# Decode compression: the paged cache rows and the first-layer weights split into fp32r high and remainder, with the rows loaded in halves

## The chip, the cores and the metric

The kernel runs on one core of a Trainium2 chip. The metric is the device time of one execution in microseconds (us), less is better. Times below are from the profiler's trace of one execution and from three timed runs. In the rows, PE is the matmul engine (PEld its weight loads), DVE the vector engine, ACT the scalar engine, POOL the general one, SP the engine that issues most DMAs; "q" behind a name is that engine's instruction queue.

## The reference, cut to what matters

The program is one layer of a sparse-attention decoder, for one prompt of 1024 tokens and 8 decode sequences with 2048 cached tokens each. The part at hand is the compression of keys and values. A cached sequence is 128 halves of 16 rows; each block is two neighbouring halves. For keys and values apart (index c), both heads (k):

```python
halves = kv[:, :n_half * CMP_STRIDE].reshape(B, n_half, CMP_STRIDE, 2, N_KV_HEADS, HEAD_DIM)
w1h = w1.reshape(2, 2, CMP_STRIDE, HEAD_DIM, CMP_HIDDEN)
h_lo = jnp.einsum('bnschd,csdf->bnchf', halves + posh[0][:, :, None, :], w1h[:, 0])
h_hi = jnp.einsum('bnschd,csdf->bnchf', halves + posh[1][:, :, None, :], w1h[:, 1])
hid = jax.nn.silu(h_lo[:, :-1] + h_hi[:, 1:])
return jnp.einsum('bnchf,cfd->bnchd', hid, w2)
```

The cached rows come from a pool of pages of 128 tokens through a page table: 16 pages for each sequence.

## The kernel before

The kernel is a chain of phases, each a block of five hand-written engine programs with a barrier at its end. The phase at hand is `compress`, called once for the prompt and once for the cache. It follows `norm_recurrent`, which loads the weights, and is followed by the prompt's attention.

For the cache, a sequence is worked in four units u = 2c + f (keys or values c, half f of the 256 hidden features). A unit is 16 fp32 matmuls (l = 0, 1 of the two halves of a block, s = 0..7 pairs of rows), each with 128 x 128 stationary weights from `m.w1` and 256 moving columns from `cache_rows`. ACT copies the l = 1 product out of PSUM (L1116), DVE adds it, shifted, to the l = 0 product (L1099), ACT applies silu (L1120). After the units, PE multiplies by the second layer (`blocks`, L1055 for keys and L1058 for values) and ACT keeps the result (L1124, L1127). The first unit of the next sequence is placed ahead of `blocks(n, 1)`.

`cache_rows` has two slots, one for each of two sequences in turn. SP loads a sequence as 16 DMAs of one page each (128 KB: 128 partitions by 1 KB), with the page's number read from the table in SBUF just ahead of each DMA (`value_load`, L997). Sequence 0 is loaded during the prompt's phase, sequence 1 at the start of the cache's phase, and from sequence 2 on SP waits (L999) until the four units that read the slot are done:

```python
page = sp.value_load(m.table[0:1, bass.ds(b * PAGES + p, 1)], min_val=0, max_val=POOL - 1)
if freed is not None:
    sp.wait_ge(product_done, freed)
sp.dma_start(m.cache_rows[:, s, bass.ds(p, 1)]...
```

The loop over the pages is a hardware loop with three pages in its body, behind a first page by itself.

fp32r is the format that the kernel's dense products use already: `SplitWeights` (L294, L304, L312 to L314) makes a high part on ACT by a copy into fp32r and a remainder on DVE by a subtraction, and replaces one fp32 product by three fp32r ones (high by high, high by low, low by high).

Of the kernel before, what the change touches and what calls it, by code (L numbers as in the profile page):

```python
# [16 lines left out]
ACT = mybir.ActivationFunctionType  # L17
# [5 lines left out]
P = 128  # L23
# [924 lines left out]
def compress(nc, m, prompt):  # L948
# [4 lines left out]
    with ExitStack() as stack:  # L953
        sem = phase(nc, stack)
        n_half = SEQ // HALF if prompt else PAGES * PAGE // HALF
        per_page = n_half if prompt else PAGE // HALF
        pages = n_half // per_page
        tag = "prompt" if prompt else "cache"
        width = KVH * n_half

        def sb(name, shape):
            return stack.enter_context(nc.sbuf_tensor(f"{tag}_{name}", shape, F32))

        if prompt:
            rows = m.v_hg[:].rearrange("p i f -> p (i f)")[:, 0:PAIRS * 2 * width].rearrange(
                "p (s c k n) -> p s c k n", s=PAIRS, c=2, k=KVH)
        else:
            rows = m.cache_rows
# [3 lines left out]
        row_halves, page_in = m.row_halves, m.page_in  # L972
# [7 lines left out]
        blocks_kept = sem("kv_blocks_kept")  # L980
        zeroed = sem("high_half_zeroed")
        block = stack.enter_context(nc.Block())
        w1 = m.w1[:]
        UNITS = 4

        def over_sequences(engine, work):
            if prompt:
                work(0, 0)
            else:
                with engine.Fori(0, DEC // 2) as i:  # L990
                    for s in range(2):
                        work(i * 2 + s, s)

        @block.sync
        def _(sp):
            def load_page(b, p, s, freed=None):
                page = sp.value_load(m.table[0:1, bass.ds(b * PAGES + p, 1)], min_val=0, max_val=POOL - 1)  # L997
                if freed is not None:
                    sp.wait_ge(product_done, freed)  # L999
                sp.dma_start(m.cache_rows[:, s, bass.ds(p, 1)].rearrange("p a s c k n -> p a (s c k n)"),  # L1000
                             m.dram["cache_cmp"][bass.ds(page, 1)].rearrange("a p f -> p a f")).then_inc(page_in[s], 16)


            first = 0 if prompt else 1
            with sp.Fori(0, PAGES) as p:
                load_page(first, p, first)
            if not prompt:
                with sp.Fori(1, DEC // 2) as i:
                    for s in range(2):
                        load_page(i * 2 + s, 0, s, freed=(i * 2 + (s - 1)) * UNITS)  # L1010
                        with sp.Fori(0, (PAGES - 1) // 3) as p:
                            for k in range(1, 4):
                                load_page(i * 2 + s, p * 3 + k, s)

        @block.tensor
        def _(pe):
            if prompt:
                pe.wait_ge(m.weights_in, 2 * 16)
                for l in range(2):
                    pe.wait_ge(m.w1_in[l], 16)  # L1020
                pe.wait_ge(m.halves_in, 4 * 16)
                for c in range(2):
                    for k in range(KVH):
                        for s in range(PAIRS):
                            last = nc.tensor.transpose(m.bank[2 * c + k][:, s * n_half:(s + 1) * n_half],
                                                       row_halves[:, 2 * c + k, 2 * s:2 * s + 2].rearrange("n s d -> n (s d)"),
                                                       m.identity[0:n_half, 0:n_half])
                        last.then_inc(turned, 1)
                pe.wait_ge(rows_kept, 4)

            def unit(n, slot, u):

                c, f = u // 2, u % 2
                if u == 0 and not prompt:
                    pe.wait_ge(page_in[slot], (n - slot + 2) * (8 * PAGES))
                for l in range(2):
                    for s in range(PAIRS):
                        if prompt:
                            out = m.bank[u][:, l * 256:l * 256 + width]
                            moving = rows[:, s, c]  # L1040
                        else:
                            out = m.bank[u][:, l * 256:l * 256 + width].rearrange("p (a x) -> p a x", a=pages)
                            moving = rows[:, slot, :, s, c].rearrange("p a k n -> p a (k n)")
                        last = nc.tensor.matmul(out, w1[:, c, l, s, f * P:(f + 1) * P], moving,  # L1044
                                                start=s == 0, stop=s == PAIRS - 1)
                last.then_inc(product_done, 1)

# [14 lines left out]
            def rest(n, slot, following):  # L1062

                for u in range(1, UNITS):
                    unit(n, slot, u)
                blocks(n, 0)
                if following:
                    unit(n + 1, 1 - slot, 0)
                blocks(n, 1)

            unit(0, 0, 0)
            if prompt:
                rest(0, 0, False)
            else:
                with pe.Fori(0, DEC // 2 - 1) as i:
                    rest(i * 2, 0, True)
                    rest(i * 2 + 1, 1, True)
                rest(DEC - 2, 0, True)
                rest(DEC - 1, 1, False)

        @block.vector
        def _(dve):
            nc.vector.memset(high[:], 0.0).then_inc(zeroed, 1)
            if prompt:
                nc.vector.memset(m.kc_prompt[:], 0.0).then_inc(zeroed, 1)
                nc.vector.memset(m.vc_prompt[:], 0.0).then_inc(zeroed, 1)
            if prompt:
                for c in range(2):
                    for k in range(KVH):
                        dve.wait_ge(turned, 2 * c + k + 1)  # L1090
                        nc.vector.tensor_copy(rows[:, :, c, k],
                                              m.bank[2 * c + k][:].rearrange("p (s n) -> p s n", s=PAIRS)).then_inc(rows_kept, 1)

            def work(n, slot):
                for u in range(UNITS):
                    dve.wait_ge(high_kept, n * UNITS + u + 1)
                    for k in range(KVH):
                        low = m.bank[u][:, 0:width].rearrange("p (a k n) -> p a k n", a=pages, k=KVH)[:, :, k]
                        last = nc.vector.tensor_tensor(  # L1099
                            before[:, u % 2, k].rearrange("p (a n) -> p a n", a=pages), low,  # L1100
                            high[:, k, 1:n_half + 1].rearrange("p (a n) -> p a n", a=pages), ALU.add)
                    last.then_inc(sum_ready, 1)

            over_sequences(dve, work)

        @block.scalar
        def _(act):
            act.sem_inc(blocks_kept, 2)
            act.wait_ge(zeroed, 3 if prompt else 1)

            def work(n, slot):
                for u in range(UNITS):
                    act.wait_ge(product_done, n * UNITS + u + 1)
                    for k in range(KVH):
                        part = m.bank[u][:, 256:256 + width].rearrange("p (a k n) -> p a k n", a=pages, k=KVH)[:, :, k]
                        last = nc.scalar.activation(high[:, k, 0:n_half].rearrange("p (a n) -> p a n", a=pages), part,  # L1116
                                                    ACT.Copy)
                    last.then_inc(high_kept, 1)
                    act.wait_ge(sum_ready, n * UNITS + u + 1)
                    nc.scalar.activation(hidden[:, u // 2, u % 2], before[:, u % 2], ACT.Silu,  # L1120
                                         bias=m.hidden_bias[:, u:u + 1]).then_inc(hidden_ready, 1)
                act.wait_ge(blocks_done, n * 2 + 1)
                target = m.kc_prompt[:, 0:n_half] if prompt else m.kc_cache[:, bass.ds(n, 1)].rearrange("p a n -> p (a n)")
                nc.scalar.activation(target, m.bank[4][:, 0:n_half], ACT.Copy).then_inc(blocks_kept, 1)  # L1124
                act.wait_ge(blocks_done, n * 2 + 2)
                target = m.vc_prompt[0:n_half] if prompt else m.vc_cache[:, bass.ds(n, 1)].rearrange("p a n -> p (a n)")
                nc.scalar.activation(target, m.bank[5][0:n_half, 0:P], ACT.Copy).then_inc(blocks_kept, 1)  # L1127

            over_sequences(act, work)
# [1088 lines left out]
def mixers(nc, m, d, start):  # L2218

    with ExitStack() as stack:  # L2220
        def sb(name, shape, dtype=F32):
            return stack.enter_context(nc.sbuf_tensor(name, shape, dtype))

        m.v_hg = sb("v_hg", [P, 9, 512])
# [189 lines left out]
```

## Time and profile before

| what | value |
|---|---|
| three timed runs, median | 2477.52 us (2473.1 to 2479.47) |
| profiled execution, first to last instruction (span) | 2478.7 us |
| PE busy over the span | 2172.4 us |
| decode compression, first matmul to last instruction | 597.36 to 834.24 us |
| mean granted clock of PE over the span | 0.938 |

The profiled execution has no other time of its own than its span; it lies inside the range of the three runs, 1.2 us above their median. Busy times are shares of the span by engine; matmuls overlap one another, so that their busy times say less than the distance from one start to the next.

### The profile page before, as it was taken

Reading aid. Unit: us, or ns where it says so; the run is one execution under the profiler, and the core shown is the slowest. Engines: PE = TensorE matmul, PEld = TensorE weight load, DVE = VectorE, ACT = ScalarE, POOL = GpSimd, SP = SyncE. Lnnn points to the kernel's source line nnn. Section 1 sums busy time; section 2 is a strip of 40 time slices with the busy share of each in tenths; the row PEclk is TensorE's granted clock in tenths of the full one; section 3 lists DMA queues with packets and bytes.
Section 4 is the critical chain, followed back from the end, with each engine's and each line's share of the span. In section 5 each row is a group of like instructions: output and inputs, shape, how many; then the busy total and the mean of one; then the engine's idle time right before and its main releaser. Section 6 shows DMA issues by size and latency. Waiting matters only on the chain. (4 is left out here: it accounts for less than half of the span.)

```text
span 2478.7 us, 37491 instructions
## 1 busy us (share of the span) xinstructions
PE 2172.4 (88%) x12893; PEld 1950.7 (79%) x12893; DVE 1048.0 (42%) x2463; ACT 608.3 (25%) x1332; POOL 47.2 (2%) x81
## 2 busy tenths in 40 slices
PE   4988989877999687896878769999999999999985
PEld 3976878667888576744766569999999999999885
DVE  6215733132000287847877235433223322334645
ACT  4213401201111133312323313322012210212442
POOL 2000000000000000000000000000000000000000
PEclk9988999888999799997989879999999999999998
DMA  3010031243222011011110131111111111111112
GB/s 107 33 34 1 1 93 47 107 137 76 71 68 68 22 49 50 6 56 35 50 37 16 36 120 45 48 42 43 51 43 43 50 43 34 51 47 39 49 42 79
DMA packets 97655, 128.10 MB, mean 52 GB/s; under 512 B 14073, under 2 KB 77586, under 8 KB 96738
## 3 DMA queue, kind: packets, MB, share of 16 engines
q1 hardware_dynamic: 88978, 118.65, 15.2%
q10 hardware_dynamic: 8592, 8.42, 1.0%
q8 instruction: 40, 0.66, 0.1%
q14 instruction: 45, 0.37, 0.0%
HBM read 117.79 MB, written 13.44 MB: 53 GB/s over the span
## 5 line engine op out<-in xcount | busy, mean ns | idle before, releaser
L312 PE MATMUL banks<-normed_high,dense_high 128*128 128x344 f32 x1248 | 401.9, 322 | 18.5 <-DVE ple_result L2108 11.2
L313 PE MATMUL banks<-normed_low,dense_high 128*128 128x344 f32 x1248 | 399.4, 320 | 0.0
L314 PE MATMUL banks<-normed_high,dense_low 128*128 128x344 f32 x1248 | 399.4, 320 | 0.0
L312 PE MATMUL banks<-xn_high,dense_high 128*128 128x344 f32 x720 | 234.4, 326 | 34.7 <-DVE dense_low L304 26.6
L312 PEld LDWEIGHTS banks<-normed_high,dense_high 128*128 128x128 f32 x1248 | 235.4, 189 | 21.6 <-DVE ple_result L2108 13.2
L313 PEld LDWEIGHTS banks<-normed_low,dense_high 128*128 128x128 f32 x1248 | 235.3, 189 | 0.3 <-issue 0.2
L314 PEld LDWEIGHTS banks<-normed_high,dense_low 128*128 128x128 f32 x1248 | 235.3, 189 | 0.0
L313 PE MATMUL banks<-xn_low,dense_high 128*128 128x344 f32 x720 | 233.1, 324 | 0.0
L314 PE MATMUL banks<-xn_high,dense_low 128*128 128x344 f32 x720 | 232.8, 323 | 0.0
L294 ACT ACTIVATE dense_high<-dense_raw 128x1024 fp32r<-128x1024 f32 (+1 forms) x92 | 90.3, 981 | 553.6 <-PE banks L314 498.5
L1044 PE MATMUL banks<-cache_rows,compress_w 128*128 128x256 f32 x1024 | 224.0, 380 | 1.5 <-DMA cache_rows<-in_cache_cmp 1.5
L1044 PEld LDWEIGHTS banks<-cache_rows,compress_w 128*128 128x128 f32 x1024 | 193.4, 190 | 27.3 <-DMA cache_rows<-in_cache_cmp 1.7
L312 PEld LDWEIGHTS banks<-xn_high,dense_high 128*128 128x128 f32 x720 | 138.3, 192 | 35.6 <-issue 26.6
L2000 DVE TENSOR_TENSOR h<-banks,h 128x344 f32 (+1 forms) x96 | 49.5, 515 | 212.1 <-PE banks L314 212.0
L314 PEld LDWEIGHTS banks<-xn_high,dense_low 128*128 128x128 f32 x720 | 138.3, 192 | 0.0
L313 PEld LDWEIGHTS banks<-xn_low,dense_high 128*128 128x128 f32 x720 | 138.0, 192 | 0.0
L304 DVE TENSOR_TENSOR dense_low<-dense_raw,dense_high 128x1024 fp32r<-128x1024 f32 (+1 forms) x92 | 104.1, 1133 | 63.2 <-ACT dense_high L294 62.9
L1327 ACT ACTIVATE probs<-banks,exp_bias 128x640 f32<-128x640 f32 (+7 forms) x128 | 89.1, 696 | 129.6 <-DVE exp_bias L1385 129.6
L1099 DVE TENSOR_TENSOR cache_hidden_before<-banks,cache_high_half 128x128 f32<-128x128 f32 x64 | 15.6, 286 | 219.7 <-ACT cache_high_half L1116 219.7
L1272 PE MATMUL banks<-identity_sb,probs 128*128 128x128 f32 x592 | 89.3, 280 | 21.3 <-POOL probs L1346 21.3
L1257 PE MATMUL banks<-k_slc_t,query_pair 128*128 128x512 f32 (+2 forms) x192 | 76.1, 507 | 34.4 <-DVE gate_pair L1425 34.4
L1285 PEld LDWEIGHTS banks<-kv_a,probs_turned 128*128 128x128 f32 x576 | 71.5, 192 | 42.8 <-ACTq L1338 25.7
(351 smaller groups left out, 3546.2 us busy)
## 6 DMA issues: line engine op xcount, KB each, us to landing
dense_raw<-in_w_gate_up SPq DMA_DIRECT2D x44, 512.0 KB, 3.4
cache_rows<-in_cache_cmp SPq DMA_DIRECT2D x128, 128.0 KB, 2.0
dense_raw<-in_w_down SPq DMA_DIRECT2D x16, 512.0 KB, 3.5
x_chunk<-in_x SPq DMA_DIRECT2D x8, 516.0 KB, 3.7
h<-in_x ACTq DMA_DIRECT2D x1, 4128.0 KB, 13.6
out_y<-result SPq DMA_DIRECT2D x8, 516.0 KB, 3.0
recurrent_raw<-in_w_feature SPq DMA_DIRECT2D x8, 512.0 KB, 3.5
query_raw<-in_w_feature SPq DMA_DIRECT2D x8, 512.0 KB, 3.8
```

The source lines that it names most:

```text
L294: self.nc.scalar.activation(self.high[:, s, 0:n], self.raw[:, s, 0:n], ACT.Copy).then_inc(self.high_ready[s], 1)
L304: self.nc.vector.tensor_tensor(self.low[:, s, 0:n], self.raw[:, s, 0:n], self.high[:, s, 0:n].bitcast(F32), ALU.subtract).then_inc(self.re ...
L312: self.nc.tensor.matmul(out, self.high[:, s, k], high[:, k, cols(g)], start=k == 0, stop=False)
L313: self.nc.tensor.matmul(out, self.high[:, s, k], low[:, k, cols(g)], start=False, stop=False)
L314: last = self.nc.tensor.matmul(out, self.low[:, s, k], high[:, k, cols(g)], start=False, stop=k == n - 1)
L1044: last = nc.tensor.matmul(out, w1[:, c, l, s, f * P:(f + 1) * P], moving, start=s == 0, stop=s == PAIRS - 1)
L1099: last = nc.vector.tensor_tensor(before[:, u % 2, k].rearrange("p (a n) -> p a n", a=pages), low, high[:, k, 1:n_half + 1].rearrange("p (a ...
L1257: last = nc.tensor.matmul(pair[:, a:b], lhs, keys[:, first * P + a:first * P + b], start=True, stop=True)
L1272: last = nc.tensor.transpose(m.turn_bank[t // 4][:, (t % 4) * P:(t % 4) * P + P], probs[:, n % 2, t * P:(t + 1) * P], m.identity[:])
L1285: last = nc.tensor.matmul(o[:, 0:P], probs_t[:, n % 2, t], v[:, first + t, at:at + P], start=t == 0, stop=t == tiles - 1)
L1327: nc.scalar.activation(probs[:, n % 2, 0:w], m.pair[n % 2][:, 0:w], ACT.Exp, scale=SCALE, bias=bias[:, n % 2, 0:1], accum_out=total[:, n % ...
L2000: nc.vector.tensor_tensor(h, m.bank[3 * s + g][:, 0:G], h, ALU.add).then_inc(banks_free[s], 1)
```

## The change

The function `compress` becomes two, `compress_prompt` and `compress_cache`. The prompt's products stay in fp32. For the cache:

- The pages are laid out in DRAM with keys and values apart, and a page is loaded as two DMAs of 64 KB (128 partitions by 512 bytes), all keys of a sequence first, then all values. `cache_rows` holds one sequence, as two halves c = 0 and 1; SP may load half c of sequence n when half c of sequence n - 1 has been split.
- ACT copies a half into fp32r (`cache_high`, L1196, 128 x 2048), DVE subtracts it from the rows (`cache_low`, L1161). PE waits for both. The high rows may be overwritten when the two units of the half before are done.
- The weights are split in the same way: the high part in the prompt's phase (L1056), the remainder partly there (L1049), partly at the start of the cache's phase (L1176).
- Each product becomes three, L1114 to L1116; a unit has 48 matmuls.
- Sequence 0 is loaded, both halves, during the prompt's phase, behind whose end the barrier stands.

```diff
+def load_page_rows(sp, m, n, c, freed=None):
+    def load(p):
+        page = sp.value_load(m.table[0:1, bass.ds(n * PAGES + p, 1)], min_val=0, max_val=POOL - 1)
+        if freed is not None and isinstance(p, int):
+            sp.wait_ge(*freed)
+        sp.dma_start(m.cache_rows[:, c, bass.ds(p, 1)].rearrange("p a s k n -> p (a s k n)"),
+                     m.dram["cache_cmp"][bass.ds(page, 1), c].rearrange("a p f -> p (a f)")).then_inc(m.page_in[c], 16)
+    load(0)
+    with sp.Fori(0, (PAGES - 1) // 3) as p:
+        for k in range(1, 4):
+            load(p * 3 + k)
...
-            first = 0 if prompt else 1
-            with sp.Fori(0, PAGES) as p:
-                load_page(first, p, first)
-            if not prompt:
-                with sp.Fori(1, DEC // 2) as i:
-                    for s in range(2):
-                        load_page(i * 2 + s, 0, s, freed=(i * 2 + (s - 1)) * UNITS)
-                        with sp.Fori(0, (PAGES - 1) // 3) as p:
-                            for k in range(1, 4):
-                                load_page(i * 2 + s, p * 3 + k, s)
+            for c in range(2):
+                load_page_rows(sp, m, 0, c)
...
+            with sp.Fori(1, DEC) as n:
+                for c in range(2):
+                    load_page_rows(sp, m, n, c, (rows_split[c], n))
...
+                        nc.tensor.matmul(out, w_high, rows[0], start=s == 0, stop=False)
+                        nc.tensor.matmul(out, w_high, rows[1], start=False, stop=False)
+                        last = nc.tensor.matmul(out, w_low, rows[0], start=False, stop=s == PAIRS - 1)
...
+            def first_half(n, before):
+                pe.wait_ge(rows_split[0], n + 1)
+                unit(n, 0, 0)
+                if before:
+                    blocks(n - 1, 1)
+                unit(n, 0, 1)
+            def second_half(n):
+                pe.wait_ge(rows_split[1], n + 1)
+                unit(n, 1, 0)
                 blocks(n, 0)
+                unit(n, 1, 1)
...
+            with dve.Fori(0, DEC - 1) as n:
+                split_low(n, 1)
+                sums(n, 0)
+                split_low(n + 1, 0)
+                sums(n, 1)
...
+            def split_high(n, c, freed=None):
+                act.wait_ge(m.page_in[c], n * (16 * PAGES) + 16 * PAGES)
+                if freed is not None:
+                    act.wait_ge(product_done, freed)
+                nc.scalar.activation(high[:, c], m.cache_rows[:, c], ACT.Copy).then_inc(rows_high[c], 1)
...
+            with act.Fori(1, DEC - 1) as n:
+                split_high(n, 1, n * UNITS)
+                keep_values(n - 1)
+                evacuate(n, 0)
+                split_high(n + 1, 0, n * UNITS + 2)
+                keep_keys(n)
+                evacuate(n, 1)
...
-    a["cache_cmp"] = np.ascontiguousarray(cache.transpose(0, 3, 6, 2, 4, 5, 1)).reshape(POOL, P, 256)
+    a["cache_cmp"] = np.ascontiguousarray(cache.transpose(0, 4, 3, 6, 2, 5, 1)).reshape(POOL, 2, P, P)
```

SP's program before, in the cache's phase: the first page of a sequence, with the wait for the slot, and the start of the loop's body (ISA rows compute an address or check the page's number, TENSOR_LOAD reads the table).

```order
L997 TENSOR_LOAD table
L997 ISA x2
L999 ISA
L1000 ISA [waits half_products_done]
L1000 DMA cache_rows<-in_cache_cmp 128x256
L1011 UNCONDITIONAL_BRANCH
L1011 ISA
```

The same place in the changed kernel, with the turn from the keys' half to the values' half (the loop's end, then the first page of values).

```order
L951 ISA
L951 TENSOR_LOAD table
L951 ISA x2
L954 ISA
L954 DMA cache_rows<-in_cache_cmp 128x128
L958 REGISTER_ALU
L958 COMPARE_AND_BRANCH
L951 TENSOR_LOAD table
L951 ISA x2
L954 ISA [waits cache_rows_split1]
```

Each DMA still has its own table read, check and address in front of it; a DMA carries half as much, and a sequence has 32 of them where it had 16.

In the values' half the loop's body has one instruction more for each page:

```order
L951 TENSOR_LOAD table
L951 ISA x2
L954 ISA
L954 REGISTER_ALU
L954 DMA cache_rows<-in_cache_cmp 128x128
```

PE's program before, at the start of the cache's phase, where it waits for the pages themselves:

```order
L1044 MATMUL banks<-cache_rows,compress_w_2782 128x256 [waits compress_page_in0]
L1044 MATMUL banks<-cache_rows,compress_w_2782 128x256 x15
L1044 MATMUL banks<-cache_rows,compress_w_2782 128x256 x48
L1055 MATMUL banks<-cache_hidden,w_k 128x128 [waits kv_blocks_kept]
L1055 MATMUL banks<-cache_hidden,w_k 128x128 x3
```

PE's program in the changed kernel, where the values' half of sequence 0 begins behind the last products of its keys' half:

```order
L1114 MATMUL banks<-cache_high,compress_w_high 128x256
L1115 MATMUL banks<-cache_low,compress_w_high 128x256
L1116 MATMUL banks<-cache_high,compress_w_low 128x256
L1114 MATMUL banks<-cache_high,compress_w_high 128x256 [waits cache_rows_split1,compress_w1_split]
L1115 MATMUL banks<-cache_low,compress_w_high 128x256
```

PE waits twice in a sequence now, once for each half, and both waits stand behind SP, ACT and DVE in turn.

## Rows read from the trace of the kernel before

**Rows 1.** The page's head and part 1: busy us, share, instructions.
```profile
span 2478.7 us, 37491 instructions
PE 2172.4 (88%) x12893; PEld 1950.7 (79%) x12893; DVE 1048.0 (42%) x2463; ACT 608.3 (25%) x1332; POOL 47.2 (2%) x81
```

**Rows 2.** Costliest groups: count, busy us, mean ns, idle before and releaser.
```profile
L1044 PE MATMUL banks<-cache_rows,compress_w 128*128 128x256 f32 x1024 | 224.0, 380 | 1.5 <-DMA cache_rows<-in_cache_cmp 1.5
```

**Rows 3.** Busy time of the cache's phase by engine (length, busy, counts, clock, DMA).
```profile
597.36:834.24 236.88, 235.78 (x1152) 209.01 (x1152) 15.62 (x64) 33.66 (x112) 0.00 (x0) 1.00 0.21 62
```

**Rows 4.** Timeline of one sequence on PE: start, us, line, count.
```profile
633.73 20.94 PE L1044 MATMUL banks<-cache_rows,compress_w 128*128 128x256 f32 x96
...
655.39 7.07 PE L1044 MATMUL banks<-cache_rows,compress_w 128*128 128x256 f32 x32
...
663.14 2.16 PE L1044 MATMUL banks<-cache_rows,compress_w 128*128 128x256 f32 x9
```

**Rows 5.** SP's waits, 560 to 835 us: total, times, longest.
```profile
SPq L1000 <- PE banks L1044: 39.9, 6, 7.3
```

**Rows 6.** SP's timeline, 625 to 647 us.
```profile
625.43 21.00 SPq L1000 DMA_DIRECT2D cache_rows<-in_cache_cmp  x16
```

**Rows 7.** SP's timeline, 654 to 676 us, the sequence behind it.
```profile
654.84 21.14 SPq L1000 DMA_DIRECT2D cache_rows<-in_cache_cmp  x16
```

**Rows 8.** SP's waits, 645 to 656 us.
```profile
SPq L1000 <- PE banks L1044: 7.3, 1, 7.3
```

**Rows 9.** Instructions of lines 1000, 997 and 1011: ns min/median/max.
```profile
L1000 SPq DMA_DIRECT2D cache_rows<-in_cache_cmp x128: 342/343/368, 573.0 to 793.3; - x128
...
L997 SPq TENSOR_LOAD <-table x128: 262/268/496, 571.9 to 792.6; - x128
...
L1011 SPq ALU_OP  x30: 37/37/41, 629.8 to 793.7; - x30
```

**Rows 10.** SP's timeline, 912 to 997 us: pages of the selected keys.
```profile
912.24 84.95 SPq L1173 DMA_DIRECT2D page_slot<-in_slc_k  x64
```

**Rows 11.** DMA issues: count, KB each, median us to landing.
```profile
cache_rows<-in_cache_cmp SPq DMA_DIRECT2D x128, 128.0 KB, 2.0
...
page_slot<-in_slc_k SPq DMA_DIRECT2D x64, 64.0 KB, 1.8
```

**Rows 12.** Busy time by engine in a dense stretch of fp32r products.
```profile
1750.00:1800.00 50.00, 50.00 (x320) 50.00 (x320) 11.62 (x17) 4.24 (x4) 0.00 (x0) 1.00 0.14 45
```

**Rows 13.** PE's timeline: fp32r products of 280 columns, six apart.
```profile
524.74 0.29 PE L530 MATMUL banks<-kv_low,xn_high 128*128 128x280 f32 x1
...
525.51 0.29 PE L530 MATMUL banks<-kv_low,xn_high 128*128 128x280 f32 x1
```

**Rows 14.** Groups by shape: the dense weights' split on DVE and ACT.
```profile
L304 DVE TENSOR_TENSOR dense_low<-dense_raw,dense_high 128x1024 fp32r<-128x1024 f32 x76 | 93.1, 1226 | 59.6 <-ACT dense_high L294 59.6
L294 ACT ACTIVATE dense_high<-dense_raw 128x1024 fp32r<-128x1024 f32 x76 | 80.3, 1057 | 503.6 <-PE banks L314 451.9 <-SPq L271 31.1 <-DMA dense_raw<-in_w_out 20.5
```

**Rows 15.** SP's timeline, 572 to 597 us, the prompt's phase.
```profile
572.99 22.55 SPq L1000 DMA_DIRECT2D cache_rows<-in_cache_cmp  x16
```

**Rows 16.** Timeline at the end of the prompt's phase.
```profile
595.87 0.27 ACT L1127 ACTIVATE vc_prompt<-banks 64x128 f32<-64x128 f32 x1 [0.66 <-PE banks L1058]
596.53 0.27 DVE L1083 MEMSET cache_high_half<- 128x258 f32 x1 [1.86 <-PEq L953]
...
597.36 0.92 PE L1044 MATMUL banks<-cache_rows,compress_w 128*128 128x256 f32 x3 [1.53 <-DMA cache_rows<-in_cache_cmp]
```

**Rows 17.** Timeline at the end of the cache's phase.
```profile
831.18 0.45 ACT L1116 ACTIVATE cache_high_half<-banks 128x128 f32<-128x128 f32 x2 [5.40 <-PE banks L1044]
...
833.96 0.28 ACT L1127 ACTIVATE vc_cache<-banks 128x128 f32 x1 [1.11 <-PE banks L1058]
```

**Rows 18.** Stretches around a long idle time of PE (columns as in rows 3).
```profile
308.60:312.80 4.20, 0.22 (x3) 0.00 (x0) 0.39 (x2) 0.60 (x1) 0.00 (x0) 1.00 0.24 69
312.80:318.80 6.00, 0.00 (x0) 0.00 (x0) 2.48 (x4) 2.11 (x2) 0.00 (x0) 0.50 0.61 212
318.80:323.10 4.30, 4.25 (x17) 3.37 (x17) 0.79 (x5) 0.00 (x0) 0.00 (x0) 0.50 0.98 302
```

More of the change, by code:

```diff
@@ L945, with compress_prompt @@
 HID = 256
-def compress(nc, m, prompt):
+def load_page_rows(sp, m, n, c, freed=None):
[9 more added lines that the diff above has]
+            load(p * 3 + k)
+def compress_prompt(nc, m):
     with ExitStack() as stack:
         sem = phase(nc, stack)
[L955 to L958, printed above, removed]
+        n_half = SEQ // HALF
         width = KVH * n_half
         def sb(name, shape):
[L962 to L968, printed above, removed]
+            return stack.enter_context(nc.sbuf_tensor(f"prompt_{name}", shape, F32))
+        rows = m.v_hg[:].rearrange("p i f -> p (i f)")[:, 0:PAIRS * 2 * width].rearrange(
+            "p (s c k n) -> p s c k n", s=PAIRS, c=2, k=KVH)
         high = sb("high_half", [P, KVH, n_half + 1])
@@ L979, in compress @@
         blocks_done = sem("kv_blocks_done")
-        blocks_kept = sem("kv_blocks_kept")
         zeroed = sem("high_half_zeroed")
+        weights_high = sem("compress_w1_high_ready")
         block = stack.enter_context(nc.Block())
-        w1 = m.w1[:]
         UNITS = 4
[L986 to L990, printed above, removed]
-                    for s in range(2):
-                        work(i * 2 + s, s)
@@ L994, in _ @@
         @block.sync
         def _(sp):
[L996 to L1001, printed above, removed]
@@ L1015, in _ @@
         @block.tensor
         def _(pe):
[L1017 to L1029, printed above, removed]
@@ L1031, in unit @@
-            def unit(n, slot, u):
+            pe.wait_ge(m.weights_in, 2 * 16)
+            for l in range(2):
+                pe.wait_ge(m.w1_in[l], 16)
+            pe.wait_ge(m.halves_in, 4 * 16)
+            for c in range(2):
+                for k in range(KVH):
+                    for s in range(PAIRS):
+                        last = nc.tensor.transpose(m.bank[2 * c + k][:, s * n_half:(s + 1) * n_half],
+                                                   m.row_halves[:, 2 * c + k, 2 * s:2 * s + 2].rearrange("n s d -> n (s d)"),
+                                                   m.identity[0:n_half, 0:n_half])
+                    last.then_inc(turned, 1)
@@ L1033, in unit @@
+            pe.wait_ge(rows_kept, 4)
+            for u in range(UNITS):
                 c, f = u // 2, u % 2
-                if u == 0 and not prompt:
-                    pe.wait_ge(page_in[slot], (n - slot + 2) * (8 * PAGES))
                 for l in range(2):
                     for s in range(PAIRS):
[L1038 to L1044, printed above, removed]
+                        last = nc.tensor.matmul(m.bank[u][:, l * 256:l * 256 + width],
+                                                m.w1[:, c, l, s, f * P:(f + 1) * P], rows[:, s, c],
@@ L1045, in unit @@
                                                 start=s == 0, stop=s == PAIRS - 1)
                 last.then_inc(product_done, 1)
+            for c in range(2):
+                pe.wait_ge(hidden_ready, 2 * (c + 1))
+                for k in range(KVH):
+                    for f in range(2):
+                        if c == 0:
+                            last = nc.tensor.matmul(m.bank[4][:, 0:n_half], m.w2_k[:, f, k], hidden[:, 0, f, k],
+                                                    start=k == 0 and f == 0, stop=k == 1 and f == 1)
+                        else:
+                            last = nc.tensor.matmul(m.bank[5][0:n_half, k * HEAD:(k + 1) * HEAD],
+                                                    hidden[:, 1, f, k], m.w2_v[:, f], start=f == 0, stop=f == 1)
+                last.then_inc(blocks_done, 1)
@@ new lines, in _ @@
+        @block.vector
+        def _(dve):
+            nc.vector.memset(high[:], 0.0).then_inc(zeroed, 1)
+            nc.vector.memset(m.kc_prompt[:], 0.0).then_inc(zeroed, 1)
+            nc.vector.memset(m.vc_prompt[:], 0.0).then_inc(zeroed, 1)
+            for c in range(2):
+                for k in range(KVH):
+                    dve.wait_ge(turned, 2 * c + k + 1)
+                    nc.vector.tensor_copy(rows[:, :, c, k],
+                                          m.bank[2 * c + k][:].rearrange("p (s n) -> p s n", s=PAIRS)).then_inc(rows_kept, 1)
+            for u in range(UNITS):
+                dve.wait_ge(high_kept, u + 1)
+                nc.vector.tensor_tensor(before[:, u % 2], m.bank[u][:, 0:width].rearrange("p (k n) -> p k n", k=KVH),
+                                        high[:, :, 1:n_half + 1], ALU.add).then_inc(sum_ready, 1)
+            dve.wait_ge(product_done, UNITS)
+            for l in range(2):
+                dve.wait_ge(weights_high, l + 1)
+                nc.vector.tensor_tensor(m.w1_low[:, 0, l], m.w1[:, 0, l], m.w1_high[:, 0, l].bitcast(F32), ALU.subtract)
@@ new lines, in _ @@
+        @block.scalar
+        def _(act):
+            act.wait_ge(zeroed, 3)
+            for c in range(2):
+                for l in range(2):
+                    nc.scalar.activation(m.w1_high[:, c, l], m.w1[:, c, l], ACT.Copy).then_inc(weights_high, 1)
+            for u in range(UNITS):
+                act.wait_ge(product_done, u + 1)
+                part = m.bank[u][:, 256:256 + width].rearrange("p (k n) -> p k n", k=KVH)
+                nc.scalar.activation(high[:, :, 0:n_half], part, ACT.Copy).then_inc(high_kept, 1)
+                act.wait_ge(sum_ready, u + 1)
+                nc.scalar.activation(hidden[:, u // 2, u % 2], before[:, u % 2], ACT.Silu,
+                                     bias=m.hidden_bias[:, u:u + 1]).then_inc(hidden_ready, 1)
+            act.wait_ge(blocks_done, 1)
+            nc.scalar.activation(m.kc_prompt[:, 0:n_half], m.bank[4][:, 0:n_half], ACT.Copy)
+            act.wait_ge(blocks_done, 2)
+            nc.scalar.activation(m.vc_prompt[0:n_half], m.bank[5][0:n_half, 0:P], ACT.Copy)
@@ new lines, in compress_cache, with sb, _, unit @@
+def compress_cache(nc, m):
+    with ExitStack() as stack:
+        sem = phase(nc, stack)
+        n_half = PAGES * PAGE // HALF
+        width = KVH * n_half
+        UNITS = 4
+        def sb(name, shape):
+            return stack.enter_context(nc.sbuf_tensor(f"cache_{name}", shape, F32))
+        over_high = sb("high_half", [P, KVH, n_half + 1])
+        before = sb("hidden_before", [P, 2, KVH, n_half])
+        hidden = sb("hidden", [P, 2, 2, KVH, n_half])
+        rows_high = [sem(f"cache_rows_high{c}") for c in range(2)]
+        rows_split = [sem(f"cache_rows_split{c}") for c in range(2)]
+        product_done = sem("cache_products_done")
+        over_kept = sem("cache_over_kept")
+        sum_ready = sem("cache_sum_ready")
+        hidden_ready = sem("cache_hidden_ready")
+        blocks_done = sem("cache_blocks_done")
+        blocks_kept = sem("cache_blocks_kept")
+        zeroed = sem("cache_high_half_zeroed")
+        weights_split = sem("compress_w1_split")
+        block = stack.enter_context(nc.Block())
+        high, low = m.cache_high, m.cache_low
+        @block.sync
+        def _(sp):
+            with sp.Fori(1, DEC) as n:
+                for c in range(2):
+                    load_page_rows(sp, m, n, c, (rows_split[c], n))
+        @block.tensor
+        def _(pe):
+            def unit(n, c, f):
+                for l in range(2):
+                    out = m.bank[2 * c + f][:, l * 256:l * 256 + width].rearrange("p (a x) -> p a x", a=PAGES)
+                    for s in range(PAIRS):
+                        rows = [part[:, c, :, s].rearrange("p a k n -> p a (k n)") for part in (high, low)]
+                        w_high, w_low = (w[:, c, l, s, f * P:(f + 1) * P] for w in (m.w1_high, m.w1_low))
+                        nc.tensor.matmul(out, w_high, rows[0], start=s == 0, stop=False)
+                        nc.tensor.matmul(out, w_high, rows[1], start=False, stop=False)
+                        last = nc.tensor.matmul(out, w_low, rows[0], start=False, stop=s == PAIRS - 1)
+                last.then_inc(product_done, 1)
+                return last
@@ L1081, in _ @@
+            def second_half(n):
+                pe.wait_ge(rows_split[1], n + 1)
+                unit(n, 1, 0)
+                blocks(n, 0)
+                unit(n, 1, 1)
+            first_half(0, False)
+            pe.wait_ge(weights_split, 2)
+            second_half(0)
+            with pe.Fori(1, DEC) as n:
+                first_half(n, True)
+                second_half(n)
+            blocks(DEC - 1, 1)
         @block.vector
         def _(dve):
-            nc.vector.memset(high[:], 0.0).then_inc(zeroed, 1)
@@ L1094, in work, with split_low @@
[L1094 to L1098, printed above, removed]
+            nc.vector.memset(over_high[:], 0.0).then_inc(zeroed, 1)
+            def split_low(n, c):
+                dve.wait_ge(rows_high[c], n + 1)
+                nc.vector.tensor_tensor(low[:, c], m.cache_rows[:, c], high[:, c].bitcast(F32),
+                                        ALU.subtract).then_inc(rows_split[c], 1)
@@ L1099, in work, with sums @@
+            def sums(n, c):
+                for f in range(2):
+                    dve.wait_ge(over_kept, n * UNITS + (2 * c + f + 1))
+                    for k in range(KVH):
+                        part = m.bank[2 * c + f][:, 0:width].rearrange("p (a k n) -> p a k n", a=PAGES, k=KVH)[:, :, k]
                         last = nc.vector.tensor_tensor(
-                            before[:, u % 2, k].rearrange("p (a n) -> p a n", a=pages), low,
-                            high[:, k, 1:n_half + 1].rearrange("p (a n) -> p a n", a=pages), ALU.add)
+                            before[:, f, k].rearrange("p (a n) -> p a n", a=PAGES), part,
+                            over_high[:, k, 1:n_half + 1].rearrange("p (a n) -> p a n", a=PAGES), ALU.add)
@@ L1108, in _ @@
             act.sem_inc(blocks_kept, 2)
[L1109 to L1113, printed above, removed]
+            act.wait_ge(zeroed, 1)
+            def split_high(n, c, freed=None):
[3 more added lines that the diff above has]
+                nc.scalar.activation(high[:, c], m.cache_rows[:, c], ACT.Copy).then_inc(rows_high[c], 1)
@@ L1114, in work, with evacuate @@
+            def evacuate(n, c):
+                for f in range(2):
+                    act.wait_ge(product_done, n * UNITS + (2 * c + f + 1))
                     for k in range(KVH):
-                        part = m.bank[u][:, 256:256 + width].rearrange("p (a k n) -> p a k n", a=pages, k=KVH)[:, :, k]
-                        last = nc.scalar.activation(high[:, k, 0:n_half].rearrange("p (a n) -> p a n", a=pages), part,
+                        part = m.bank[2 * c + f][:, 256:256 + width].rearrange("p (a k n) -> p a k n", a=PAGES, k=KVH)[:, :, k]
+                        last = nc.scalar.activation(over_high[:, k, 0:n_half].rearrange("p (a n) -> p a n", a=PAGES), part,
```

88 lines of the change are left out of this document (45 added, 43 removed).

## The prediction

> **What bounds the kernel now.** I read the page's head first: PE is busy 2172 of 2478.7 us [rows 1], so PE paces most of the program. Then the costliest groups: the cache's first-layer products stand there with 1024 records and almost no idle time in front of them [rows 2]. The program has 512 of these matmuls (8 sequences, 4 units, 16 each), so the trace writes an fp32 product as two records. The window over the whole phase shows PE busy 235.78 of 236.88 us at clock 1.00, with DVE at 15.62 and ACT at 33.66 [rows 3]. So this phase is bound by PE and by nothing else.
>
> The timeline of one sequence gives PE's pace. 96 records take 20.94 us [rows 4]; less the last one's length of 0.38 [rows 2], that is 95 distances of 0.216 us, so 0.43 us for an fp32 product. From one sequence's start to the next it is 663.14 - 633.73 = 29.4 us [rows 4].
>
> Last I read SP, which looks idle because issues are not counted as busy. Its waits for a free slot add up to 39.9 us in six waits [rows 5], so the loads have only 6 to 7 us to spare in a sequence. 16 issues take 21.00 us from the first to the end of the last [rows 6]; less the last issue of 0.34 us [rows 9], 20.66 us for 15 distances, 1.38 us each. The next issue of the sequence behind comes at 654.84 [rows 7], 8.75 us after the last start, of which 7.3 are the wait [rows 8]: without it a turn between sequences costs 1.45 us. SP thus needs 22.1 us for 16 issues.
>
> **What the change does to PE.** fp32r products of 344 columns come 320 to 50 us, 0.156 us each [rows 12]; of 280 columns, six distances take 0.77 us, 0.128 each [rows 13]. The line through both gives 0.118 us at 256 columns, an estimate, since no row has that width. A half is 96 such products, 11.3 us, and one `blocks` adds 0.8 us (the 32 records from 655.39 end their distances at 662.3, and the next unit starts at 663.14 [rows 4]): 12.1 us. A sequence would take PE 24 us instead of 29.4. As bounds for the width not shown I take 0.118 below and fp32's distance of 0.216 above; the likelier is the lower one, because the two widths shown lie on one line through nearly zero.
>
> **What it does to SP.** A sequence has 32 issues where it had 16. The question is whether an issue of half the bytes costs half. The rows of line 1000 say what an issue is made of: 0.343 us for the DMA instruction, 0.268 us for reading the table [rows 9], the rest address arithmetic, check and branch, and none of these knows the bytes. The nearest row shows it outright: the attention's pages are 64 KB each [rows 11], read through the same table, and 64 of them take 84.95 us [rows 10], 1.34 us each. So the price stays. Where that row shows an issue at 1.34 us with a landing 1.8 us later [rows 11], the Trainium skill (DMA: Bandwidth & Descriptors, section "Issuing engines are not separate DMA queues") says that the sequencer's time to initiate a DMA is usually small relative to the DMA itself; by that rule the doubled issues would cost nothing and PE would set the pace, which is the third rival below, and rows 10 speak against it.
>
> The keys' half takes 20.66 + 1.45 = 22.1 us. The values' half has one register instruction more in each of 15 issues (the third order listing); it is busy 37 ns [rows 9], and with its fetch I take 0.08 us, 1.2 us a half; the outer loop's turn adds about 0.25 us. That makes 23.55 us, and 45.7 us a sequence. That is nearly twice PE's 24 us. SP becomes the bound: seven sequences are loaded inside the phase.
>
> **The sum.** The starting point is SP's first issue in the prompt's phase at 572.99 [rows 15], which nothing in the change moves.
> - Prompt's phase: 16 issues took 22.55 us [rows 15]. Now there are 32. The sequence number is a constant there, as in rows 10, so I take 1.34 us: 31 x 1.34 + 1.3 for the values' half puts the last issue at 615.8. Before, the last work ended at 596.14 (the ACT row) and the next phase's first instruction came at 596.53 [rows 16]; with the same 0.4 the phase starts at about 616.7. PE's prompt work ends where it did, so PE stands idle for 20 us. The new ACT copies of the weights (four of 128 x 2048) and DVE's two subtractions lie in front of or behind that work and are covered by SP; uncovered they would be some 8 and 5 us.
> - First rows: ACT and DVE split 128 x 2048, taken as twice the 128 x 1024 rows: 2.1 and 2.45 us [rows 14]. With the memset ahead (0.27), SP's first wait ends at 621.7 and its first issue is at 621.8.
> - Stream: seven sequences of 45.67 us, less the last turn of 1.70: last issue at 939.8.
> - Behind it: landing 1.8 [rows 11], ACT 2.1, DVE 2.45 and 0.1 of signals: PE's last half starts at 946.2. It takes 12.1 us.
> - Clock: PE waits about 11 us in front of each half. A 10.3 us idle time shows the granted clock at 0.50 (1.2 GHz) from 312.8 on, and still there for the first 4.3 us of work [rows 18]. Elsewhere this only eats into PE's waiting; in the last half I add 4 us.
> - End: from the last product to the last ACT instruction 3.1 us [rows 17].
>
> This ends at 965.4 instead of 834.24: 131.2 us later. The phases behind are untouched, apart from two semaphores more to clear (0.1 us). 2478.7 + 131.2 = 2609.9 for the profiled execution; the runs' median lies 1.2 us lower, so 2609 us.
>
> Can the new waits add to SP's stream? SP waits for half c of the sequence before to be split. That happens 6 to 7 us after its last issue, while SP is busy for 22 us with the other half, so no wait. ACT's copies queue its evacuations behind a page wait, and PE's `blocks` behind those; this delays the evacuations by up to a half, but the copy of a half waits only for products of a sequence earlier, done some 20 us before. It costs nothing while PE's half (12 us, or 16 with the low clock) fits in 22.
>
> **Rivals.**
> - *PE at half clock becomes the pace.* If the waits kept the granted clock at 0.50 throughout, a product would take 0.236 us and a half 22.7 + 1.2 = 23.9 us, just over SP's 22.8: 16 x 23.9 + 621.7 + 3.1 = 1007, which is 2650 us. For it: rows 18. Against it: at that pace PE hardly idles, and in rows 3 a PE without idle time has clock 1.00.
> - *The width of 256 columns is bad for fp32r.* At 0.216 us a half is 21.4 us, still below SP's; only the last half grows, by 9 us, inside the range. If it ran as full fp32, 0.43 us each, a half is 42 us and PE paces: 16 x 42 + 622 + 3 = 1297, 2940 us. Nothing in the rows speaks for it but that the width isn't shown. This is also the case in which the change does not do what it says.
> - *Not slower: an issue's price falls with its bytes.* At 0.70 us an issue, SP needs 22.4 us a sequence, under PE's 24.2. The prompt's phase ends as before, PE starts at 601, and 8 x 24.2 us plus 3.1 end at 797: 37 us faster, 2440 us. It decides below 0.92 us: 572.99 + 256 issues plus 27 us of start and end meet 834.24 there. Against it: rows 10.
>
> **How the numbers follow.** SP's issues as the bound: 0.87. Half clock: 0.05. Full fp32 price: 0.03. Cheap issues: 0.05. Within the first case the low end is the price of rows 10 for all issues (224 x 0.087 = 19.5 us less), no extra in the prompt's phase and no clock loss: 2584; I take 2582 for the landing and split times, which I rounded up. The high end is the half-clock case, 2650, which also holds the 0.216 bound (2618). A measurement tells 0.3%, some 7 us, from no change; only the cheap issues end on the faster side, and a price near 0.92 us, which no row suggests, would give the same.
>
> **What would show it.** In the changed profile SP should issue without a wait from about 622 to 940 us, 1.34 to 1.5 us apart, and PE should wait some 11 us ahead of each half, for DVE's split, which follows a landing. The cache's phase should start near 617, and end near 965. Products should start 0.118 us apart at clock 1.00. It is wrong if the issues of 64 KB come closer together than 1.3 us, if SP is found waiting for a split in the middle of the phase, or if PE runs through without idle time.

## The result, and the profile after

| | time, median (us) | runs | ratio to before, 95% interval |
|---|---|---|---|
| before | 2478.38 | 2473.1 to 2479.47 | |
| changed | 2605.85 | 2604.19 to 2606.27 | 1.0522 (1.0504 to 1.0539) |

The change makes the kernel slower by 127.5 us. The forecast was 2609 us, in 2582 to 2650.

The page of the changed kernel: its head, part 1, and from part 5 the groups of the phase (busy us, mean ns, idle time in front and what ended it).

```profile
span 2603.7 us, 39640 instructions
PE 2165.6 (83%) x13405; PEld 1968.3 (76%) x13405; DVE 1090.7 (42%) x2479; ACT 642.0 (25%) x1348; POOL 47.1 (2%) x81
...
L1114 PE MATMUL banks<-cache_high,compress_w_high 128*128 128x256 f32 x512 | 163.0, 318 | 133.8 <-DVE cache_low L1161 133.8
...
L1161 DVE TENSOR_TENSOR cache_low<-cache_rows,cache_high 128x2048 fp32r<-128x2048 f32 x16 | 36.7, 2291 | 258.5 <-ACT cache_high L1196 258.5
```

PE's busy time fell a little against [rows 1], and the span grew: PE now stands idle for 133.8 us in front of its products where it had 1.5 [rows 2]. The row blames DVE's subtraction, DVE's row blames ACT's copy. The waits of the phase tell what ACT stood for. The view is who waited for whom, 600 to 965 us on ACT (total, times, longest).

```profile
ACT cache_high L1196 <- DMA cache_rows<-in_cache_cmp: 221.8, 14, 17.3
```

So the chain ends at the DMAs. Whether they were slow or late is told by the issues' row: a landing is as quick as for the other 64 KB pages of [rows 11].

```profile
cache_rows<-in_cache_cmp SPq DMA_DIRECT2D x256, 64.0 KB, 1.7
```

They were late, because SP issued them one behind another. SP's timelines of the prompt's phase (571 to 617 us), of the whole cache's phase (618 to 945), and of three halves in turn: keys (665.2 to 687.2), values (687.3 to 710.5), and the next sequence's keys (710.6 to 732.5):

```profile
571.72 41.84 SPq L954 DMA_DIRECT2D cache_rows<-in_cache_cmp  x32
```

```profile
618.88 320.59 SPq L954 DMA_DIRECT2D cache_rows<-in_cache_cmp  x224
```

```profile
665.34 21.10 SPq L954 DMA_DIRECT2D cache_rows<-in_cache_cmp  x16
```

```profile
687.51 22.37 SPq L954 DMA_DIRECT2D cache_rows<-in_cache_cmp  x16
```

```profile
711.27 21.07 SPq L954 DMA_DIRECT2D cache_rows<-in_cache_cmp  x16
```

224 issues in 320.59 us are 1.43 us each on average; one by one they come 1.28 to 1.82 us apart. SP's waits over the same time (560 to 990 us) hold only one for a split, the first, and it is over before the 320 us begin:

```profile
SPq L954 <- DVE cache_low L1161: 4.0, 1, 4.0
```

In these 320 us SP never waits, and the profile's busy table has no column for it. PE meanwhile works at two clocks. One keys' half by windows (length, PE, PEld, DVE, ACT, POOL busy, granted clock, DMA share, GB/s): the wait, the first and the second part of the work.

```profile
687.00:692.17 5.17, 0.00 (x1) 0.00 (x1) 2.35 (x2) 2.41 (x4) 0.00 (x0) 0.50 0.17 51
692.17:697.20 5.03, 5.03 (x23) 5.03 (x24) 0.83 (x4) 1.35 (x4) 0.00 (x0) 0.50 0.14 40
697.20:706.80 9.60, 9.60 (x82) 9.60 (x81) 0.00 (x0) 0.00 (x0) 0.00 (x0) 1.00 0.17 48
```

The clock that was 1.00 throughout in [rows 3] is at 0.50 (1.2 GHz) at the start of the half, after the idle time. The half takes some 15 us instead of 12, and it does not matter, since the next half's rows are ready only 8 us after its end. The end of the phase, on ACT's timeline, answers to [rows 17]:

```profile
962.73 0.28 ACT L1217 ACTIVATE vc_cache<-banks 128x128 f32<-128x128 f32 x1 [1.20 <-PE banks L1130]
```

From SP's first issue to there it is 963.0 - 571.7 = 391.3 us; before, 834.2 - 573.0 = 261.3. The 130.0 us between them hold the whole loss: the profiled span grew by 125.0 us (2478.7 to 2603.7), as what lies ahead of SP's first issue is 1.3 us shorter and what lies behind the phase 3.8 us, which is within the 6.4 us that the runs of before differ by.

Of the runs below, one_product's profiled execution was a slower one (2633 us), so only SP's stretch is read from it.

### The profile page after: what moved, and what is told of

It is laid out like the page before. It is cut to its first block and busy times, and to the rows that moved or that the text cites. A ratio compares the mean times of both kernels' runs of the same rounds, so it can differ in the third digit from the quotient of the medians.

```text
span 2603.7 us, 39640 instructions
## 1 busy us (share of the span) xinstructions
PE 2165.6 (83%) x13405; PEld 1968.3 (76%) x13405; DVE 1090.7 (42%) x2479; ACT 642.0 (25%) x1348; POOL 47.1 (2%) x81
## 5 line engine op out<-in xcount | busy, mean ns | idle before, releaser
L1114 PE MATMUL banks<-cache_high,compress_w_high 128*128 128x256 f32 x512 | 163.0, 318 | 133.8 <-DVE cache_low L1161 133.8
L312 PE MATMUL banks<-xn_high,dense_high 128*128 128x344 f32 x720 | 234.4, 326 | 33.8 <-DVE dense_low L304 25.6
L1114 PEld LDWEIGHTS banks<-cache_high,compress_w_high 128*128 128x128 f32 x512 | 111.2, 217 | 137.0 <-DVE cache_low L1161 137.0
L1115 PE MATMUL banks<-cache_low,compress_w_high 128*128 128x256 f32 x512 | 158.0, 309 | 0.0
L1116 PE MATMUL banks<-cache_high,compress_w_low 128*128 128x256 f32 x512 | 157.8, 308 | 0.0
L1161 DVE TENSOR_TENSOR cache_low<-cache_rows,cache_high 128x2048 fp32r<-128x2048 f32 x16 | 36.7, 2291 | 258.5 <-ACT cache_high L1196 258.5
L1115 PEld LDWEIGHTS banks<-cache_low,compress_w_high 128*128 128x128 f32 x512 | 111.5, 218 | 0.0
```

Source lines behind the costliest of these rows:

```text
L312: self.nc.tensor.matmul(out, self.high[:, s, k], high[:, k, cols(g)], start=k == 0, stop=False)
L1114: nc.tensor.matmul(out, w_high, rows[0], start=s == 0, stop=False)
L1115: nc.tensor.matmul(out, w_high, rows[1], start=False, stop=False)
L1116: last = nc.tensor.matmul(out, w_low, rows[0], start=False, stop=s == PAIRS - 1)
L1161: nc.vector.tensor_tensor(low[:, c], m.cache_rows[:, c], high[:, c].bitcast(F32), ALU.subtract).then_inc(rows_split[c], 1)
```

## The experiments

Theory A: SP's issues are the bound, and the doubled number of them costs the time. Rival B: the new products, or the clock under them, cost it. Rival C: the bytes do, moved in runs of 512 and not 1024 bytes and in small transfers. Each ratio is to the kernel before, run beside it on the same chip.

### halves_only: the loads alone

```diff
-                sp.dma_start(m.cache_rows[:, s, bass.ds(p, 1)].rearrange("p a s c k n -> p a (s c k n)"),
-                             m.dram["cache_cmp"][bass.ds(page, 1)].rearrange("a p f -> p a f")).then_inc(page_in[s], 16)
+                sp.dma_start(m.cache_rows[:, s, bass.ds(p, 1), h * 4:h * 4 + 4].rearrange("p a s c k n -> p a (s c k n)"),
+                             m.dram["cache_cmp"][bass.ds(page, 1), :, h * P:(h + 1) * P].rearrange("a p f -> p a f")).then_inc(page_in[s], 16)
...
+                        for h in range(2):
+                            load_page(i * 2 + s, 0, s, h, freed=None if h else (i * 2 + (s - 1)) * UNITS)
```

> The fp32 products of before, but each page loaded as two DMAs of 64 KB, each with its own table read (32 issues a sequence). Theory A (SP's issues are the bound): SP issues without a wait for 7 sequences, 45 us each, from about 615 us on; the cache's phase ends near 965 and the time is about 2610 us, as with the whole change. Rival B (the price of the fp32r products or the clock makes the change slow): as before, 2478 us. Rival C (512-byte runs and small transfers are slow in themselves): also slower, but with landings well above 2 us.

Measured: 2612.68 us, ratio 1.0549 (1.0531 to 1.0567). No fp32r product stands in this phase, no split, and still the whole loss is there. Its SP timeline of the cache's phase (614.4 to 945 us) and its row of DMA issues:

```profile
615.54 321.85 SPq L1000 DMA_DIRECT2D cache_rows<-in_cache_cmp  x224
```

```profile
cache_rows<-in_cache_cmp SPq DMA_DIRECT2D x256, 64.0 KB, 1.8
```

224 issues at 1.44 us, the same pace as in the changed kernel, and landings of 1.8 us. B falls; C would want slow landings and doesn't get them.

### whole_pages: the new products alone

```diff
-        sp.dma_start(m.cache_rows[:, c, bass.ds(p, 1)].rearrange("p a s k n -> p (a s k n)"),
-                     m.dram["cache_cmp"][bass.ds(page, 1), c].rearrange("a p f -> p (a f)")).then_inc(m.page_in[c], 16)
+        sp.dma_start(m.cache_rows[:, :, bass.ds(p, 1)].rearrange("p c a s k n -> p c (a s k n)"),
+                     m.dram["cache_cmp"][bass.ds(page, 1)].rearrange("a c p f -> p (a c) f")).then_inc(m.page_in[0], 16)
```

> The changed kernel, but keys and values of a page loaded by one DMA of 128 KB in runs of 512 bytes (16 issues a sequence, same bytes, same number of runs). The one slot is then free only when both halves are split. Theory A: SP needs 22 us for a sequence and then waits some 12 us for the landing, two copies and two subtractions; about 35 us a sequence, the phase ends near 875, time about 2518 us. Rival B: the products are the same, so no gain, 2600 us or more. Rival C: the runs are the same, so about 2600 us.

Measured: 2519.31 us, ratio 1.0192 (1.0145 to 1.0239). Same bytes, runs of the same 512 bytes, half the issues: 87 us of the 127 are back. The rest is the single slot, which SP now has to wait for. SP's waits, 600 to 840 us:

```profile
SPq L954 <- DVE cache_low L1160: 78.9, 7, 11.5
```

Seven waits of 11 us where the changed kernel's 320 us have none. So this version is not held by issues but by the chain landing, copies, subtractions, next load, as the expectation had it.

### one_product: a third of PE's work

```diff
-                        nc.tensor.matmul(out, w_high, rows[0], start=s == 0, stop=False)
-                        nc.tensor.matmul(out, w_high, rows[1], start=False, stop=False)
-                        last = nc.tensor.matmul(out, w_low, rows[0], start=False, stop=s == PAIRS - 1)
+                        last = nc.tensor.matmul(out, w_high, rows[0], start=s == 0, stop=s == PAIRS - 1)
```

> The changed kernel with only the product high by high: the two products with the remainders are left out of the result. PE has a third of the work. Theory A: SP's stream is untouched, only the last half is shorter by 7 to 10 us: about 2597 us. Rival B: the phase shrinks with PE's work, far below 2500 us.

Measured: 2596.82 us, ratio 1.0487 (1.0469 to 1.0504): 9 us from 1024 products less. They took 0.12 us each, so some 125 us of PE's work were removed for 9 us of time. SP's stretch is that of the changed kernel, 320.62 against 320.59 us, so what was saved lies behind SP's last issue, in the last half, where the expectation had 7 to 10 us. SP's timeline, 655 to 976 us:

```profile
655.18 320.62 SPq L954 DMA_DIRECT2D cache_rows<-in_cache_cmp  x224
```

### no_table and no_check: cheaper issues, same DMAs

The first takes the page's number from the loop, so that it leaves the table out and loads other pages than the table names; the second leaves the check of the number against its bounds out.

```diff
-        page = sp.value_load(m.table[0:1, bass.ds(n * PAGES + p, 1)], min_val=0, max_val=POOL - 1)
+        page = n * PAGES + p
```

> The changed kernel, with the page number counted by the loop and not read from the page table, so that other pages are loaded than the table names; bytes, DMAs and products are the same. Theory A: an issue loses the table read, the address behind it and the check, some 0.57 of 1.39 us; about 0.82 us an issue, 27 us a sequence, the phase ends near 812 and the time is about 2457 us. Rival C (bytes, runs, landings): no change, 2605 us. Rival B: no change.

```diff
-        page = sp.value_load(m.table[0:1, bass.ds(n * PAGES + p, 1)], min_val=0, max_val=POOL - 1)
+        page = sp.value_load(m.table[0:1, bass.ds(n * PAGES + p, 1)])
```

> The changed kernel, with the check of the page number against its bounds left out; the result is the same. An issue loses two instructions on SP, some 0.27 us from start to start. Theory A: 256 issues x 0.27 = 69 us less than the changed kernel, about 2537 us. Rival C: no change, 2605 us.

Measured: no_table 2453.79 us, ratio 0.9921 (0.9900 to 0.9941); no_check 2536.19 us, ratio 1.0245 (1.0229 to 1.0262). SP's timelines of the cache's phase, of no_table (602 to 790 us) and of no_check (608 to 870):

```profile
602.25 180.87 SPq L954 DMA_DIRECT2D cache_rows<-in_cache_cmp  x224
```

```profile
608.98 255.16 SPq L954 DMA_DIRECT2D cache_rows<-in_cache_cmp  x224
```

An issue costs 0.81 us without the table, 1.14 without the check and 1.43 with both, and the time follows: 256 issues x 0.29 us = 74 us for the check, 70 measured. The number of bytes, the runs and the DMAs are the same, so C falls. At 0.81 us SP needs 25.8 us a sequence, beside PE's 25.2 (201.5 us for 8 sequences). Sequence 0 is loaded ahead, and this lead lasts: once PE has started, it no longer stands idle. PE's window from the first to the last product in no_table (columns as above):

```profile
602.10:803.60 201.50, 201.48 (x1656) 201.49 (x1656) 52.92 (x79) 58.43 (x122) 0.00 (x0) 0.99 0.26 73
```

### shared_queues: half of the pages issued by GpSimd

```diff
+def load_page_rows(engine, m, n, c, first, count, arrived, freed=None):
...
+            with sp.Fori(1, DEC) as n:
+                for c in range(2):
+                    load_page_rows(sp, m, n, c, 0, BY_SP, m.page_in, (rows_split[c], n))
+        @block.gpsimd
+        def _(pool):
+            with pool.Fori(1, DEC) as n:
+                for c in range(2):
+                    load_page_rows(pool, m, n, c, BY_SP, PAGES - BY_SP, m.pool_in, (rows_split[c], n))
...
+                act.wait_ge(m.pool_in[c], n * (16 * (PAGES - BY_SP)) + 16 * (PAGES - BY_SP))
```

> The changed kernel, with pages 0 to 7 of each half issued by SP and pages 8 to 15 by GpSimd, which is idle in this phase; each has its own table reads and its own semaphore. Bytes, runs and products are as in the changed kernel. Theory A (the issues of one queue are the bound): if GpSimd's issue costs no more than SP's 1.4 us, a half is issued in 11 us, below PE's 12; PE becomes the bound, 24 to 25 us a sequence, the phase ends near 800 and the time is about 2443 us, faster than both kernels. At 2.8 us an issue GpSimd would set 45 us a sequence again, about 2600 us. Rival C (bytes and runs): no change, 2605 us.

Measured: 2452.1 us, ratio 0.9908 (0.9894 to 0.9922). This beats both kernels: 154 us under the changed one, and 22.5 us, 0.9%, under the one before, with the same split, the same DMAs and the table read by both engines. GpSimd's timeline (640 to 700 us) shows its pace, two of its issues 38 apart:

```profile
640.87 0.54 POOL L955 DMA_DIRECT2D cache_rows<-in_cache_cmp  x1 [1.01 <-issue]
...
697.74 0.54 POOL L955 DMA_DIRECT2D cache_rows<-in_cache_cmp  x1 [1.21 <-DVE cache_low L1175]
```

That is 1.50 us an issue, two short waits for a split included, hardly more than SP's 1.43. PE then runs from the first to the last product without idle time (window, columns as above):

```profile
602.03:803.50 201.47, 201.47 (x1656) 201.47 (x1656) 53.80 (x79) 57.87 (x122) 60.16 (x112) 0.99 0.25 73
```

201.5 us for 8 sequences are 25.2 us each, against 29.4 before. This is what the three fp32r products are worth. The last two columns, DMA share and GB/s, also speak against C: the same transfers run at 73 GB/s here, where the changed kernel's phase had 43:

```profile
618.75:960.00 341.25, 231.59 (x1656) 228.40 (x1656) 52.50 (x79) 55.66 (x122) 0.00 (x0) 0.81 0.15 43
```

The expectation of 2443 us was 9 us too low: 1.0 us a sequence too few for PE. The phase begins at 602.0 and not at 597.4 as in [rows 16], since PE first waits for a copy and a subtraction.

## Why the prediction was right, and where it was off

- *What bounded the kernel before, and what would bound it.* PE before, SP's issues after: shown. The changed profile has SP without a wait for 320 us, one_product shows that PE's work hardly matters, no_table and no_check that the issue's instructions do.
- *Price of an issue doesn't fall with its bytes.* Shown by halves_only: 1.44 us for 64 KB. The sum had 45.67 us a sequence; measured from start to start (the three halves above, less the last issue's 0.34) are 20.76 + 1.41 for the keys' half and 22.03 + 1.73 for the values' half, 45.9. So the values' half is longer by 1.27 us, where 1.2 was forecast for its extra instructions, and the two turns took 1.41 and 1.73 us where 1.45 and 1.70 were taken. The sign "closer together than 1.3 us" holds of the mean only, 1.38 us in a keys' half: single issues come 1.28 us apart.
- *Prompt's phase.* 32 issues from 571.7, the last at 613.2: 41.5 us, where the sum had 42.8. The phase itself began 1.3 us earlier than before.
- *Splits and landing.* ACT's copy took 1.91 and DVE's subtraction 2.29 us where twice the smaller rows gave 2.1 and 2.45; landing 1.7 for 1.8.
- *PE's products.* Mis-sized: 0.118 us was forecast from two wider shapes. At clock 1.00 the changed kernel's timeline of PE has thirty distances in 3.66 us, 0.122 us each:

```profile
622.38 0.29 PE L1116 MATMUL banks<-cache_high,compress_w_low 128*128 128x256 f32 x1
...
626.04 0.29 PE L1116 MATMUL banks<-cache_high,compress_w_low 128*128 128x256 f32 x1
```

  It cost nothing here, and of the 9 us in shared_queues' expectation it makes 6 (8 sequences of 192 products, 0.004 us each).
- *Waits in front of PE.* 11 us were forecast, 7.0 to 11.1 measured behind sequence 0, because each half loses two to three us to the low clock. The sum put 4 us of that into the last half, which was too much; the half took 14.5 us in place of 16.1.
- *The sum.* 131.2 us forecast for the phase, 130.0 measured from SP's first issue to the end. That it is so close is in part luck, as the terms' errors cancel: up to the first issue of the cache's phase 48.8 us forecast and 47.2 measured, the stream 318.0 and 320.3, from its last issue to the end 25.6 and 23.9.
- *Rivals.* PE at half clock did not come: the clock was at 0.50 when each half began after a wait, and at 1.00 when it ended. Its price was too high as well: at 0.50 products came 0.214 us apart (thirteen distances from the first line below to the second) and not 0.236, so that a half at that clock would take some 22 us, an estimate with twice 0.8 us for `blocks`, just under SP's 23.

```profile
619.12 0.42 PE L1115 MATMUL banks<-cache_low,compress_w_high 128*128 128x256 f32 x1
...
621.90 0.40 PE L1116 MATMUL banks<-cache_high,compress_w_low 128*128 128x256 f32 x1
```

  Full fp32 price fell with 0.122 us. Cheap issues: the row of 64 KB pages was the better witness, and no_table shows that the rival's mechanism was sound: at 0.81 us an issue, under the 0.92 of the rival, the change does win. The Trainium skill (DMA: Bandwidth & Descriptors, section "Issuing engines are not separate DMA queues") calls the time to initiate a DMA usually small relative to the DMA itself; here it is 1.43 us beside a landing of 1.7, and because landings overlap and issues don't, the issues set the pace. The Trainium skill says in the same section that issuing from several engines saves only that time; shared_queues agrees, with landings no shorter than before, and saved 154 us.

## What to carry to other kernels

An engine that only issues DMAs has no busy time in a profile, so ask of it what is asked of PE: how many issues a round, what each costs from start to start, table read, check and loop included, and how long its wait for a free slot is. That wait is all the slack there is; here 6 to 7 us in 29.4, and a change that doubled the issues used it up more than three times over. Halving a transfer to free buffers sooner pays only if its issues still fit under the stage's bound, or if a second, idle queue takes half of them.

## What the runs showed of the hardware that was not expected

- The check of a loaded page number against its bounds costs as much as reading it: 0.29 us of 1.43 an issue go when it is left out, and the read with its address arithmetic takes another 0.33.
- GpSimd issues a 64 KB DMA with a page number read from SBUF at 1.50 us, nearly SP's pace, though its own DMA instruction is busy for 0.54 us where SP's takes 0.34. The landing is 2.1 us (GpSimd) beside 1.8 (SP) in that kernel.
- Two records of an fp32 product took 0.43 us together; one fp32r product of the same 256 columns took 0.122. Three are thus 0.37, and the saving of 15% is all that the split can give these products where PE is the bound.
